# Recurrence work spread over three engines, and a new order of the delta projections, in a two-block transformer kernel

## The edit

In the recurrence, ScalarE copies the turned keys (VectorE did), the diagonal comes from two accumulated products with the two directions' keys (before: one product with their sum, made by VectorE), and for the backward direction GpSimd scales the query halves of the seven levels as well as the key halves. In the delta projections, the padding of a block comes after the silu of an earlier one from block 4 on, the first branch's output gate is interleaved with the first blocks, the length products of queries and keys and the turns of the last two value blocks come after the last projection, in banks of their own, with the keys' lengths first, and the keys are turned head by head as their lengths are done.

```diff
@@ act_keys(unit), ScalarE
+            act.wait_ge(k_turned, unit + 1)
+            act.copy(kTs[u].rearrange("p d t -> p (d t)"), b[0][:, 0:256]).then_inc(k_copied, 1)
             for d in range(2):
...
-        def dve_keys(unit):
...
-            dve.tensor_copy(kTs[u].rearrange("p d t -> p (d t)"), b[0][:, 0:256]).then_inc(k_copied, 1)
-            dve.wait_ge(k_copied, unit + 1)
-            dve.tensor_tensor(ksums[u], kTs[u][:, 0, :], kTs[u][:, 1, :], ADD).then_inc(k_summed, 1)
...
-            pe.wait_ge(k_summed, unit + 1)
-            mm(b[3][:, 0:P], ksums[u], qh[:, h, cols]).then_inc(diag_out, 1)
+            pe.wait_ge(k_copied, unit + 1)
+            product(b[3][:, 0:P], [(kTs[u][:, d, :], qh[:, h, cols]) for d in range(2)]).then_inc(diag_out, 1)
@@ dve_scale(unit, d)
-            for Ev, qv, kv in views(unit, d):
-                dve.tensor_tensor(Ev[:, :, tq, :], Ev[:, :, tq, :], qv[:, :, tq, :], MUL).then_inc(q_scaled, 1)
+            if d == 0:
+                for Ev, qv, kv in views(unit, d):
+                    dve.tensor_tensor(Ev[:, :, tq, :], Ev[:, :, tq, :], qv[:, :, tq, :], MUL).then_inc(q_scaled, 1)
@@ pool_scale(unit, d)
                 pool.tensor_tensor(Ev[:, :, ts, :], Ev[:, :, ts, :], kv[:, :, ts, :], MUL).then_inc(k_scaled, 1)
+                if d == 1:
+                    pool.tensor_tensor(Ev[:, :, tq, :], Ev[:, :, tq, :], qv[:, :, tq, :], MUL).then_inc(k_scaled, 1)
...
-    lengths_of = [flat(dq[:, 2 * i:2 * i + 2, :]) for i in range(2)] + [dk[:, j, :] for j in range(4)]
+    lengths_of = [dk[:, j, :] for j in range(4)] + [flat(dq[:, 2 * i:2 * i + 2, :]) for i in range(2)]
...
+    def spread_bank(i):
+
+        return psum[(6, 7, 0, 1, 2, 3)[i]]
+
     def length_spread_pe(i):
         pe.wait_ge(roots_known, k_unit + 1)
         if i >= 2:
-            pe.wait_ge(l2_done, i - 1)
+            pe.wait_ge(dn_padded, 7 + i)
...
@@ delta_inputs, on_pe
                 elif o == 1:
+                    gates_pe()
+                elif o == 2:
                     hg_spread()
-                elif o == 2:
-                    gates_pe()
                 if 3 <= o <= 8:
                     length_sums_pe(o - 3)
                 if o == 8:
                     pe.wait_ge(*dn_exp(1))
-                if o >= 9:
-                    turn_v(o - 1)
                 if o == 9:
                     length_sums_pe(6)
                     length_sums_pe(7)
-                elif o == 10:
-                    length_spread_pe(0)
-                    length_spread_pe(1)
-                elif o == 11:
-                    length_spread_pe(2)
-                    length_spread_pe(3)
-            turn_v(11)
+                if o in (9, 10):
+                    turn_v(o - 1)
+            for i in range(4):
+                length_spread_pe(i)
+            turn_v(10)
             length_spread_pe(4)
             length_spread_pe(5)
+            turn_v(11)
@@ delta_inputs, on_act
             act.wait_ge(padded, 4)
-            hg_roots()
             padding(0)
             padding(1)
+            hg_roots()
             for o in range(DN_BLOCKS):
...
-                if o + 2 < DN_BLOCKS and o not in (8, 9):
+                if o < 4:
                     padding(o + 2)
                 act.activation(dst, dst, ACT.Silu).then_inc(dn_silu, 1)
                 if o < 8:
                     squares_act(o)
-                if o == 8:
-                    length_roots_act()
-                if o >= 9:
-                    copying(o - 1)
-                if o in (8, 9):
+                if 4 <= o < DN_BLOCKS - 2:
+                    if o == 8:
+                        copying(8)
+                        length_roots_act()
                     padding(o + 2)
+                if o == 10:
+                    copying(9)
+                    copying(10)
             copying(11)
@@ delta_inputs, on_dve
             gates_dve()
-            hg_invert()
-            hg_outputs()
             for o in range(DN_BLOCKS):
+                if o == 1:
+                    hg_invert()
+                elif o == 2:
+                    hg_outputs()
                 if o == 10:
                     length_roots_dve()
-                elif o == 11:
-                    lengths_dve(0)
-                    lengths_dve(1)
...
-            for i in range(2, 6):
+            for i in range(6):
                 lengths_dve(i)
@@ turn_keys
-            pe.wait_ge(l2_done, 6)
-            pe.wait_ge(dv_copied, 4)
-            for n in range(NT):
-                for h in range(HH):
-                    ins = pe.transpose(psum[2 + n][:, h * P:(h + 1) * P], dk[:, h, n * P:(n + 1) * P], ident)
+            for h in range(HH):
+                pe.wait_ge(l2_done, h + 1)
+                for n in range(NT):
+                    ins = pe.transpose(key_bank(h)[:, n * P:(n + 1) * P], dk[:, h, n * P:(n + 1) * P], ident)
                 ins.then_inc(kn_turned, 1)
...
```

More of the change, by code:

```diff
@@ L1582, in build @@
     kT2 = take(2 * P).rearrange("p (d t) -> p d t", d=2)
-    ksum = take(P)
     att = take(P)
@@ L1848, in build @@
     kTs = [kT2, take(2 * P).rearrange("p (d t) -> p d t", d=2)]
-    ksums, atts = [ksum, take(P)], [att, take(P)]
+    atts = [att, take(P)]
     HG_UNITS = 2 * HH
-    k_turned, k_copied, k_summed, span_out, span_exp = (signal("k_turned"), signal("k_copied"), signal("k_summed"),
+    k_turned, k_copied, span_out, span_exp = (signal("k_turned"), signal("k_copied"),
                                                         signal("span_products"), signal("span_exp"))
@@ L1918, in dve_scale @@
             dve.wait_ge(span_exp, 4 * unit + 2 * d + 2)
-            for Ev, qv, kv in views(unit, d):
-                dve.tensor_tensor(Ev[:, :, tq, :], Ev[:, :, tq, :], qv[:, :, tq, :], MUL).then_inc(q_scaled, 1)
+            if d == 0:
+                for Ev, qv, kv in views(unit, d):
+                    dve.tensor_tensor(Ev[:, :, tq, :], Ev[:, :, tq, :], qv[:, :, tq, :], MUL).then_inc(q_scaled, 1)
             dve.tensor_tensor(Es[u][d][:, 7, :], Es[u][d][:, 7, :], qh[:, h, cols], MUL).then_inc(q_scaled, 1)
         def pool_scale(unit, d):
-            ts = d
+            ts, tq = d, 1 - d
             pool.wait_ge(span_exp, 4 * unit + 2 * d + 2)
@@ L1928, in pool_scale, with pe_levels @@
                 pool.tensor_tensor(Ev[:, :, ts, :], Ev[:, :, ts, :], kv[:, :, ts, :], MUL).then_inc(k_scaled, 1)
-        def pe_levels(unit, d, scaled_):
+                if d == 1:
+                    pool.tensor_tensor(Ev[:, :, tq, :], Ev[:, :, tq, :], qv[:, :, tq, :], MUL).then_inc(k_scaled, 1)
+        def pe_levels(unit, d):
             n, h, u, cols, b = place(unit)
-            pe.wait_ge(q_scaled, 8 * scaled_)
-            pe.wait_ge(k_scaled, 7 * scaled_)
+            pe.wait_ge(q_scaled, dve_scaled[unit, d])
+            pe.wait_ge(k_scaled, pool_scaled[unit, d])
             for part, (l0, l1) in enumerate(((0, 4), (4, 7))):
@@ L1983, in recurrence @@
             steps.append(step)
-        scale_order = {}
+        dve_scaled, pool_scaled = {}, {}
+        of_dve, of_pool = 0, 0
         put_before = {}
@@ L1988, in recurrence @@
                 if stage in (1, 2):
-                    scale_order[unit, stage - 1] = len(scale_order) + 1
+                    of_dve += (8, 1)[stage - 1]
+                    of_pool += (7, 14)[stage - 1]
+                    dve_scaled[unit, stage - 1], pool_scaled[unit, stage - 1] = of_dve, of_pool
                 if stage in (2, 3):
@@ L2000, in on_pe @@
                     elif stage in (2, 3):
-                        pe_levels(unit, stage - 2, scale_order[unit, stage - 2])
+                        pe_levels(unit, stage - 2)
                     else:
@@ L2021, in on_dve @@
                 for stage, unit in step:
-                    if stage == 0:
-                        dve_keys(unit)
-                    elif stage == 1:
+                    if stage == 1:
                         dve_diagonal(unit)
@@ L2150, in build @@
     k_unit, p_unit = few_roots(6)
-    lengths_of = [flat(dq[:, 2 * i:2 * i + 2, :]) for i in range(2)] + [dk[:, j, :] for j in range(4)]
-    length_columns = ([[4 * i + n for n in range(4)] for i in range(2)] +
-                      [[8 + 4 * n + j for n in range(NT)] for j in range(4)])
+    lengths_of = [dk[:, j, :] for j in range(4)] + [flat(dq[:, 2 * i:2 * i + 2, :]) for i in range(2)]
+    length_columns = ([[8 + 4 * n + j for n in range(NT)] for j in range(4)] +
+                      [[4 * i + n for n in range(4)] for i in range(2)])
     def squares_act(o):
@@ L2184, in length_spread_pe @@
         if i >= 2:
-            pe.wait_ge(l2_done, i - 1)
+            pe.wait_ge(dn_padded, 7 + i)
         for n, c in enumerate(length_columns[i]):
-            ins = mm(psum[6 + i % 2][:, n * P:(n + 1) * P], root[:, c:c + 1].broadcast_to([P, P]), ident)
+            ins = mm(spread_bank(i)[:, n * P:(n + 1) * P], root[:, c:c + 1].broadcast_to([P, P]), ident)
```

(20 more changed lines are left out.)

## The computation

```python
def gla_chunk_scan(q, k, v, log_f, s0):      # first branch, each direction
    ...
        cum = jnp.cumsum(fc, axis=2)
        diff = cum[:, :, :, None, :] - cum[:, :, None, :, :]
        decay = jnp.where(incl, jnp.exp(jnp.where(incl, diff, 0.0)), 0.0)
        attn = jnp.einsum('bhtd,bhsd,bhtsd->bhts', qc, kc, decay)
        o = jnp.einsum('bhtd,bhde->bhte', qc * jnp.exp(cum), state) + jnp.einsum('bhts,bhse->bhte', attn, vc)
...
def deltanet_branch(cols_c, cols_x, conv_w, a_log, dt_bias, norm_w):
    def prep(cols, conv_fn):
        q, k, v, z, b_fwd, b_bwd, a_fwd, a_bwd = cols
        qkv = jax.nn.silu(conv_fn(jnp.concatenate([q, k, v], axis=-1), conv_w))
        q, k, v = jnp.split(qkv, 3, axis=-1)
        q = l2_normalize(to_heads(q, DN_HEADS)) * (DN_HEAD_DIM ** -0.5)
        k = l2_normalize(to_heads(k, DN_HEADS))
        v = to_heads(v, DN_HEADS)
    ...
```

## Baseline

| | before |
|---|---|
| median of 3 runs | 1947.69 us (1945.42 to 1948.63) |
| the profiled execution's own time | 1945.1 us |
| its span in the profile | 1943.1 us |
| mean granted TensorE clock | 0.94 |
| busy share of the span: PE, DVE, ACT, POOL | 92%, 62%, 31%, 6% |
| recurrence, one unit in the steady part | about 10.2 us |

### One profiled run, no edit

One profiled execution on the slowest core, in us unless ns is written; L12 is line 12 of the kernel. 1 busy time (PEld: TensorE's weight loads), 2 busy tenths in 40 slices (PEclk: granted clock), 3 DMA queues, 4 the chain that ended last, 5 costly groups with the idle time before them and its releaser, 6 DMA issues. The chain is left out here.

```text
span 1943.1 us, 23896 instructions
## 1 busy us (share of the span) xinstructions
PE 1787.5 (92%) x9782; PEld 1497.6 (77%) x9782; DVE 1210.5 (62%) x1872; ACT 593.1 (31%) x724; POOL 108.5 (6%) x252
## 2 busy tenths in 40 slices
PE   7999898999999999999997698798899899999996
PEld 2667587999888799989886564697898788778885
DVE  1465846999555498962125776566673454497884
ACT  1121223333100333335252222100001443367672
POOL 0210000111100000000003300000000000000000
PEclk9897999999899899998899988899899799999998
DMA  9762005888554567740041010000000453498891
GB/s 401 257 264 96 1 1 217 324 324 322 219 217 173 206 257 277 276 196 1 1 195 65 1 38 28 1 1 1 1 1 1 174 216 131 152 370 325 343 339 51
DMA packets 39553, 313.90 MB, mean 162 GB/s; under 512 B 4384, under 2 KB 4384, under 8 KB 20896
## 3 DMA queue, kind: packets, MB, share of 16 engines
q1 hardware_dynamic: 20736, 243.35, 32.1%
q0 software_dynamic: 18720, 69.21, 9.8%
HBM read 311.50 MB, written 1.05 MB: 161 GB/s over the span
## 5 line engine op out<-in xcount | busy, mean ns | idle before, releaser
L151 PE MATMUL bank<-arena,ring 128*128 128x256 f32 (+2 forms) x1520 | 388.2, 417 | 14.0 <-PEq L224 4.8
L151 PEld LDWEIGHTS bank<-arena,ring 128*128 128x128 f32 x1520 | 289.7, 197 | 100.2 <-issue 52.9
L151 PE MATMUL bank<-arena 128*128 128x128 f32 (+5 forms) x2132 | 294.8, 302 | 45.4 <-DVE arena L1954 12.2
L151 PEld LDWEIGHTS bank<-arena 128*128 128x128 f32 (+3 forms) x2132 | 258.8, 196 | 68.0 <-DVE arena L1921 16.0
L151 PE MATMUL bank<-ffn_in_parts,gate_up_high 128*128 128x512 f32 x704 | 248.4, 395 | 0.0
L2818 DVE TENSOR_TENSOR expert_low<-ring,expert_high 128x2048 fp32r<-128x2048 f32 x96 | 215.5, 2287 | 45.9 <-ACT expert_high L2814 45.9
L2814 ACT CAST expert_high<-ring 128x2048 fp32r<-128x2048 f32 x96 | 178.6, 1910 | 62.6 <-PE bank L151 58.5
L151 PE MATMUL bank<-ffn_in_parts,ring_low 128*128 128x256 f32 x704 | 197.4, 280 | 0.0
L452 DVE SCALAR_TENSOR_TENSOR arena<-arena,silu_c 128x1024 f32<-128x1024 f32 x126 | 156.2, 1279 | 6.1 <-DMA arena<-back 6.0
L151 PEld LDWEIGHTS bank<-ffn_in_parts,gate_up_high 128*128 128x128 f32 x704 | 132.2, 188 | 28.2 <-issue 0.5
L151 PE MATMUL bank<-expert_high,slot_tokens_high 128*128 128x512 f32 x320 | 129.6, 405 | 9.0 <-DVE x L2986 6.0
(11 more groups left out here) (313 smaller groups left out, 2386.2 us busy)
## 6 DMA issues: line engine op xcount, KB each, us to landing
ring<-stream SPq DMA_DIRECT2D x43, 3072.0 KB, 10.9
ring<-moe SPq DMA_DIRECT2D x96, 1024.0 KB, 5.1
arena<-back POOLq DMA_DIRECT2D x128, 512.0 KB, 5.1
par<-params SPq DMA_DIRECT2D x1, 2818.0 KB, 17.6
ring<-stream SPq DMA_DIRECT2D x1, 2048.0 KB, 25.2
x<-xin SPq DMA_DIRECT2D x1, 1024.0 KB, 5.2
arena<-ctx SPq DMA_DIRECT2D x1, 1024.0 KB, 7.3
arena<-ctx POOLq DMA_DIRECT2D x1, 1024.0 KB, 5.0
```

The costliest lines, as they stand in the source:

```text
L151: return pe.matmul(out_, lhsT, rhs, start=start, stop=stop, **kw)
```

## Expected

VectorE was taken to hold most of a recurrence unit, TensorE the delta projections from the fifth block. Recurrence near zero and delta projections 14.5 us less gave 1947.7 - 14.5, about 1933 us, between 1929 and 1938.5.

## Measured

New time over old: 0.9949, so faster.

The kernel with the change takes 1937.21 us (median of 5 runs, 1934.20 to 1938.96) against 1948.63 us (5 runs); the ratio is 0.9949, 95% interval 0.9932 to 0.9966. The profiled execution took 1934.2 us.

What follows compares the result with a forecast made beforehand.

Steps and rivals of the forecast that it cites:

- the recurrence near zero: Recurrence: each unit 0.2 us longer, some 1.4 us over seven, against 1.1 us given back by the last unit.
- the delta projections at 14.5 us: Delta projections: next stage begins 15.5 us earlier, less 1 us for a low clock after the remaining wait.
- only about 0.3 us a unit: Recurrence: of 1.03 us taken off VectorE, only about 0.3 us shortens a unit, since masked puts wait for TensorE.
- The strongest way to the other side: Recurrence: GpSimd sets the unit, its products slowed by VectorE's; whole about 1954 us; any slower result had chance 0.02.
- The terms named for that way: Recurrence: 2.5 us more in each of eight units; delta projections: the tail's products slow again at 10 us each.
- 15.5 us less: End of the delta projections: keys turned near 1222 on the timeline, where the next stage had begun at 1237.7.

## Review

### Why the prediction was right in direction and wrong in its two halves

The change made the kernel faster because the delta projections' tail lost its waits and with them TensorE's low clock: alone on the old recurrence they make it 17.3 us faster (ratio 0.9911, 0.9885 to 0.9938). The recurrence part gave about 7 us of that back, because GpSimd's longer run held up VectorE's forward scaling and, behind it, TensorE, so the whole came to 1937.2 us, 9.9 us less by the ratio (0.9949). The forecast of 1933 us, 14.5 less, had the sign and, roughly, the size; it put the recurrence near zero and the delta projections at 14.5 us, and both were off. That the total landed near 1933 us is partly luck: in the profiles the recurrence came out about 7 us worse than forecast and the delta projections 4.7 us better.

**The recurrence: the step that failed.** The forecast said that GpSimd's longer run would lie over VectorE's forward scaling (the seven products that scale a unit's forward queries, 1.47 us before) and stretch it by half a microsecond, that a unit would get 0.2 us longer and the last unit give 1.1 us back. The overlap came, and where the engines took turns and the clock was full, the scaling took 1.98 us, as forecast, and a unit 10.1 us, no longer than before (10.2). Two things were left out, and the stage took 99.4 us in place of 91.9:

- VectorE can wait through many GpSimd instructions and not only between them. In three of eight units one of its products took some 2 us, until GpSimd's run ended, and the seven took 2.8 us. At full clock (measured with filler products in TensorE's wait) such a unit takes 10.9 us.
- The wait reached TensorE's clock. Inside a wait of 2.17 us for the scaled queries the granted clock fell from 1.00 (2.4 GHz) to 0.50 (1.2 GHz), and the 14 products behind it took 3.35 us in place of 1.83. Two units in a row went this way and took 13.1 and 13.4 us; one with a wait of only 1.37 us took 12.6. With six filler products in that wait the clock stayed at 1.00 until the last units and the stage took 92.1 us in place of 99.4, though the scalings were as long as before or longer. That is 7.3 us through the clock, and the ratios of the whole kernels, 0.9914 against 0.9949, give about the same. The kernel before had lost some 2.3 us in this way itself (an estimate, from its units of 11.19 and 11.53 us at 0.81 and 0.85 against 10.2 at 1.00), so about 5 of the recurrence's 7.5 us came through the clock and the rest through the longer scaling.

The cause of both is the overlap and not the amount of GpSimd's work: with its 14 backward products held until the scaling was done, the stage took 86.0 us and the whole kernel 1920.4 us (ratio 0.9871, 0.9845 to 0.9896). With the backward queries back on VectorE, and the key copy and two diagonal products kept, it took 93.2 us, so those two are not the cause. The forecast's term that taking the keys and seven scalings off VectorE saves only about 0.3 us a unit was too low: without the overlap a unit takes 9.27 us at full clock, 0.9 less than before.

The Trainium skill, page "SBUF — State Buffer", states in the section "Who interferes with whom" that a VectorE instruction with two inputs in SBUF contends with a GpSimd instruction that reads SBUF, and in the section "SBUF: two separate sides" that whichever of the two starts first gets the shared port pair for the whole instruction. The traces agree that they contend (seven products: 1.03 us alone, 1.98 us beside GpSimd), but one VectorE product took 2.00 us, through several GpSimd products of 0.32 us each; there the measurement goes beyond the page.

**The strongest way to the other side** had GpSimd's products slowing down under VectorE's. They did not: 21 took 6.05 us, 0.29 us each, as the 14 did in 4.10 us. Nor were the tail's products slow. The terms named for that way (20 us, and two products at 10 us in place of 7.1, less the 1 us already allowed) add up to about 1958 us and not 1954.

**The delta projections: right mechanism, size too small.** The forecast had TensorE's tail loose, the turn of the ninth block's values waiting for nothing, a wait of 2.6 us left at the next value turn, and 15.5 us less, of which it took off 1 us for a low clock. The first value turn waits for nothing and the second waits 2.68 us, but the gain was 19.2 us in the profiles. It divides, from the stage's start, into 1.9 us ahead of the fifth block, nothing from the fifth to the tenth (37.46 us in both), 4.7 us up to the eleventh product, 6.2 us up to the twelfth, and 6.4 us behind its start. No low clock followed the remaining wait: the eleventh and twelfth products took 7.03 us each, and the last three stretches ran at 1.00, before at 0.84, 0.72 and 0.79. Over these three TensorE's busy time fell from 42.8 to 31.9 us for the same work in another order, its idle time from 11.7 to 5.2. The clock was thus the larger term, and the forecast named it only for one product (9.93 against 7.11 us). Most of its miss of 4.7 us is in three terms: 1.8 us ahead of the eleventh product, which started 67.35 us after the stage's start and was forecast at 69.1, because the gain ahead of the fifth block was not forecast; 1.6 us in the keys' turn, from the last convolution to the next stage 4.1 us, forecast 5.7; and the 1 us for a low clock that did not come.

Silu ahead of padding is one part of this and not the whole: alone on the kernel before it gave 4.5 us (ratio 0.9977, 0.9964 to 0.9990; 9.6 us of the stage in its one profile), and taken back out of the changed kernel it made the stage 3.6 us longer. How the rest divides between the earlier convolutions and the new order of the tail was not tried.

### What to carry to other kernels

Before work goes from VectorE to GpSimd, lay GpSimd's new run over VectorE's timeline: an instruction of VectorE with two inputs in SBUF that falls inside it can wait until that run ends, as one did here for 2.00 us, and one semaphore wait that moved the run elsewhere took 13 us off the recurrence. Price a wait of TensorE not by its length alone: where it lets the granted clock fall, the products behind it take longer as well (14 took 3.35 us in place of 1.83), and where a change removes such waits the gain can be larger than their sum: in the tail of the delta projections TensorE's idle time fell by 6.4 us and its busy time by 10.9.

### What the runs showed of the hardware that was not expected

- A VectorE product of 128x64 elements took 2.00 us beside a run of GpSimd products, of which each took 0.32 us; in other units of the same execution the two engines alternated, and seven products took 1.98 us. VectorE's predicated copies took no longer beside GpSimd's run (seven in 2.38 to 2.40 us) than without it (2.37 to 2.39).
- The same instructions of the recurrence took 99.4 us in one kernel and 106.9 us in another that differed only behind them, with a different number of units with the long scaling (three and seven of eight) and of turns, the stretches from one unit's start to the next, at a clock near 0.76 (three and four). What decides it is open.
- With twelve filler matmul instructions in 1.50 us of a waiting time the clock stayed at 1.00. The Trainium skill, page "TensorE: Matmul & The Clock Gate", Part 1, says that "the default state is throttled, and activity releases the throttle"; the filled kernel agrees, with 1.00 in seven turns against 0.76 to 0.97 in five of them without the fillers.
